# Summing layer 1's modulation products on VectorE inside layer 0's dense feed-forward

### What does this kernel compute?

```python
D_MODEL, SEQ, CTX_LEN, DEPTH, FF_DENSE = 1024, 256, 256, 2, 2816
sc, scc = silu(c), silu(c_ctx)                                # one row of 1024 each
m  = split(sc  @ ada_w[layer] + ada_b[layer], 6)              # ada_w[layer]: 1024 x 6144, f32, 24 MB
mc = split(scc @ ada_w[layer] + ada_b[layer], 6)
h = modulate(rmsnorm(x, nw[0]), m[0], m[1])                   # and hc from the context, with mc
y, yc = mixer(h, hc)                                          # layer 0: attention || DeltaNet, layer 1: attention || SSD
x = x + m[2] * rmsnorm(y, nw[1])
x = x + m[5] * rmsnorm(ffn(modulate(rmsnorm(x, nw[2]), m[3], m[4])), nw[3])
# ffn: layer 0 dense SwiGLU (1024 -> 2816 -> 1024), layer 1 top-2 of 8 experts
```

### What does the change do?

The 24 slots of layer 1 are gone from the in-projection and from attention. In their place GpSimd loads the same 24 MB in 48 pieces of 512 KB (128 x 1024) into two buffers, during steps 0 to 13 or so of the dense feed-forward; it loads a piece when DVE is done with the piece two before. DVE multiplies each piece by a conditioning scalar of each partition and adds it to a running sum, 64 operations on 128 x 1024, which form four units of 16. After feed-forward steps 2 to 13 it does 6, 5 and 5 of them in turn. In units 0 and 1 each piece serves two operations, in units 2 and 3 one. PE adds over the partitions with four f32 matmuls at the start of steps 6, 9, 12 and 15, each after a whole unit, and turns the rows at steps 10, 13 and 16. Bias, norm rows and gate rows go by GpSimd's queue too.

```diff
@@ groups, in-projection, attention @@
-        GROUPS = [(l, g) for l in range(2) for g in range(3)]
+        GROUPS = [(0, g) for g in range(3)]
...
-                    for p in range(1, 13)}
-        IN_STAGE, IN_TURN = {3: 1, 6: 2, 9: 3, 12: 4}, {4: 1, 7: 2, 10: 3, 13: 4}
...
+                    for p in range(1, 7)}
+        IN_STAGE, IN_TURN = {3: 1, 6: 2}, {4: 1, 7: 2}
...
-                  lambda dve, j: (gates_dve(dve, j), ada_dve_beside(dve, j)), bias_ready=(s_ncol, 4),
-                  pe_beside=ada_pe_beside, sp_beside=ada_sp_beside)
+                  gates_dve, bias_ready=(s_ncol, 4))
@@ the new job @@
+        HALF = ONE // 2
+        LAND, PART = [cut(0, HALF), cut(HALF, HALF)], [cut(2 * HALF, HALF), cut(3 * HALF, HALF)]
+        s_mod_w, s_mlu, s_mlb, s_mlp, s_mls, s_mlt, s_mlc1, s_mlg, s_mlo1 = [sem(f"mod1_w{i}") for i in range(2)], *(sem(f"mod1_{x}") for x in
+            ("part_summed", "bias_in", "product", "staged", "turned", "cols_made", "gates_made", "gates_stored"))
+        MOD_UNITS = [[(0, k, half, ((0, 0), (1, 1))) for k in range(KD)] for half in range(2)] + \
+                    [[(g, k, half, ((half, 0),)) for k in range(KD) for half in range(2)] for g in (1, 2)]
+        MOD_LOADS = [(u, *load) for u, unit in enumerate(MOD_UNITS) for load in unit]
+        MOD_OPS = [(u, q, k, part, v) for q, (u, g, k, half, uses) in enumerate(MOD_LOADS) for part, v in uses]
+        uses_through = [sum(op[1] <= q for op in MOD_OPS) for q in range(len(MOD_LOADS))]
+        UNIT_OPS = 2 * KD
+        MOD_STEPS = {2 + 3 * u + i: range(UNIT_OPS * u + a, UNIT_OPS * u + b) for u in range(4) for i, (a, b) in enumerate(((0, 6), (6, 11), (11, 16)))}
+        MOD_STAGE, MOD_COLS, MOD_PRODUCT = {9: 0, 12: 1, 15: 2}, {10: 0, 13: 1, 16: 2}, {6: 0, 9: 1, 12: 2, 15: 3}
+
...
+        def mod_pool(pool):
+            pool.wait_ge(s_otp, KD * T)
+            mod_load_bias(pool, 0)
+            for q, (u, g, k, half, _) in enumerate(MOD_LOADS):
+                if q >= 2:
+                    pool.wait_ge(s_mlu, uses_through[q - 2])
+                a = g * ONE + half * HALF
+                pool.dma_start(LAND[q % 2], adaw[1][:, k, a:a + HALF]).then_inc(s_mod_w[q % 2], 16)
+                if u >= 2 and (k, half) == (KD - 1, 1):
+                    pool.wait_ge(s_mls, g)
+                    if g == 2:
+                        mod_store_gates(pool, 1)
+                    mod_load_bias(pool, g)
+            mod_store_gates(pool, 2)
+            pool.wait_ge(s_mlo1, 64)
+            for which in range(2):
+                pool.dma_start(G[:, 2 + which, :], gate_dram[1, which, 0:1, :].to_broadcast([P, D])).then_inc(s_g_next, 16)
+
+        def mod_sums(dve, n):
+            for i in MOD_STEPS.get(n, ()):
+                u, q, k, part, v = MOD_OPS[i]
+                dve.wait_ge(s_mod_w[q % 2], 16 * (q // 2) + 16)
+                c = scP[:, k, v:v + 1]
+                if k == 0:
+                    if u:
+                        dve.wait_ge(s_mlp, u)
+                    dve.tensor_scalar(PART[part], LAND[q % 2], c, None, ALU.mult).then_inc(s_mlu, 1)
+                else:
+                    dve.wait_ge(s_mlu, i - 1)
+                    dve.scalar_tensor_tensor(PART[part], LAND[q % 2], c, PART[part], ALU.mult, ALU.add).then_inc(s_mlu, 1)
+
...
+        def mod_product(pe, u):
+            pe.wait_ge(s_mlu, UNIT_OPS * (u + 1))
+            if u >= 2:
+                pe.wait_ge(s_mlc1, u - 1)
+            for j in ((0, 1) if u == 0 else (2, 3) if u == 1 else range(4)):
+                for v in range(2 if u < 2 else 1):
+                    x = PART[v][:, (j % 2) * 512:(j % 2) * 512 + 512] if u < 2 else PART[j // 2][:, (j % 2) * 512:(j % 2) * 512 + 512]
+                    mm = pe.matmul(bank[7][32 * j:32 * j + 8, :], cst("eighth")[:, 7 - v:15 - v], x, start=(v == 0), stop=(v == 1 or u >= 2))
+            mm.then_inc(s_mlp, 1)
+
+        def mod_turn(pe, g):
+            pe.wait_ge(s_mls, g + 1)
+            for b in range(4):
+                mm = pe.transpose(bank[7][:, b * P:b * P + P], stage[:, b * P:b * P + P], ident)
+            mm.then_inc(s_mlt, 1)
+
@@ the last dense feed-forward block: SP, POOL, PE, DVE @@
-                load_gates(sp, (1, 2, 3, 5), s_g_far)
+                load_gates(sp, (1, 5), s_g_far)
...
-                        sp.wait_ge(s_otp, KD * T)
+                        sp.wait_ge(s_mlp, 4)
                         load_2(sp, 0)
...
                 scan_pool(pool)
-                pool.memset(abias[:, :], 0.0).then_inc(s_zr, 1)
                 o_roots(pool)
+                pool.memset(G[:, 4, 0:512], 0.0).then_inc(s_zr, 1)
+                mod_pool(pool)
                 d_roots(pool)
...
                 for n in range(2, NF):
+                    if n in MOD_PRODUCT:
+                        mod_product(pe, MOD_PRODUCT[n])
+                    if n in MOD_COLS:
+                        mod_turn(pe, MOD_COLS[n])
...
                 for n in range(NF):
                     split_13(n + 2)
+                    if n in MOD_STAGE:
+                        mod_stage(dve, MOD_STAGE[n])
                     dve.wait_ge(s_sl, n + 1)
                     dve.wait_ge(s_h3, n + 1)
                     dve.tensor_tensor(GT[n // 2][:, n % 2, :], sl[:, n % 2, :], bank[4 + n % 2][:, :], ALU.mult).then_inc(s_g, 1)
+                    if n in MOD_COLS:
+                        mod_cols(dve, MOD_COLS[n])
+                    mod_sums(dve, n)
```

More of the change, by code:

```diff
@@ L254, in build @@
         IN_SLOTS = {p: tuple(range(8 * ((p - 1) // 3) + 3 * ((p - 1) % 3), 8 * ((p - 1) // 3) + 3 * ((p - 1) % 3) + SLOTS_OF[(p - 1) % 3]))
-                    for p in range(1, 13)}
-        IN_STAGE, IN_TURN = {3: 1, 6: 2, 9: 3, 12: 4}, {4: 1, 7: 2, 10: 3, 13: 4}
[L257 to L280, removed]
+                    for p in range(1, 7)}
+        IN_STAGE, IN_TURN = {3: 1, 6: 2}, {4: 1, 7: 2}
+        IN_LOADS = {p: tuple(m + 3 for m in IN_SLOTS[p] if m + 3 < n_deferred) for p in IN_SLOTS}
         s_wi0 = [sem(f"in_w{i}") for i in range(3)]
@@ L515, in _ @@
                         load_in(sp, p + NWR)
-                    if p in (3, 6, 9):
+                    if p in (3, 6):
                         ada_close_group(sp, p // 3)
-                ada_close_group(sp, 4)
                 sp.wait_ge(s_misc, 96)
@@ L1301, in build @@
         s_wo = [sem(f"l0_out_w{k}") for k in range(KD)]
-        s_g_near, s_g_far = sem("gates_spread_out"), sem("gates_spread_later")
+        s_g_near, s_g_far, s_g_next = sem("gates_spread_out"), sem("gates_spread_later"), sem("gates_spread_for_layer1")
         s_p1, s_vn, s_pk, s_p2, s_se, s_st, s_tm, s_o0, s_oadd = (sem(f"scan_{x}") for x in
@@ new lines, in mod_load_bias @@
+        def mod_load_bias(pool, g):
+            for j in range(4):
+                a = g * ONE + j * 512
+                pool.dma_start(abias[32 * j:32 * j + 2, :], t["ada_b"][1:2, a:a + 512].to_broadcast([2, 512])).then_inc(s_mlb, 16)
+            if g in GATES:
+                half, i, _ = GATES[g]
+                for jj in range(2):
+                    j = 2 * half + jj
+                    pool.dma_start(anorm[32 * j:32 * j + 2, :], t["norm_w"][1, i:i + 1, jj * 512:jj * 512 + 512].to_broadcast([2, 512])).then_inc(s_mlb, 16)
@@ new lines, in mod_store_gates @@
+        def mod_store_gates(pool, g):
+            half, _, which = GATES[g]
+            pool.wait_ge(s_mlg, g)
+            for jj in range(2):
+                j = 2 * half + jj
+                pool.dma_start(gate_dram[1, which, :, jj * 512:jj * 512 + 512], stage[32 * j:32 * j + 2, :]).then_inc(s_mlo1, 16)
+        def mod_pool(pool):
[15 more added lines that the diff above has]
+                pool.dma_start(G[:, 2 + which, :], gate_dram[1, which, 0:1, :].to_broadcast([P, D])).then_inc(s_g_next, 16)
@@ new lines, in mod_stage, with mod_cols @@
+        def mod_stage(dve, g):
+            dve.wait_ge(s_mlp, g + 2)
+            dve.wait_ge(s_mlb, (64, 160, 256)[g])
+            if g == 2:
+                dve.wait_ge(s_mlo1, 32)
+            dve.tensor_tensor(stage[:, :], bank[7][:, :], abias[:, :], ALU.add).then_inc(s_mls, 1)
+        def mod_cols(dve, g):
+            dve.wait_ge(s_mlt, g + 1)
+            turned = bank[7][:, :].rearrange("p (m j c) -> p j m c", m=4, j=4)
+            for half, j in MODS[g]:
+                of = turned[:, 2 * half:2 * half + 2, :, :]
+                if j % 2 == 0:
+                    ins = dve.tensor_copy(modc[:, 1, j, :, :].rearrange("p (a m) v -> p a m v", a=2), of[:, :, :, 0:2])
+                else:
+                    w = cols[:, 0, (4 + j - 1) * 8:(4 + j) * 8].rearrange("p (a m) -> p a m", a=2)
+                    for v in range(2):
+                        ins = dve.scalar_tensor_tensor(modc[:, 1, j, :, v].rearrange("p (a m) -> p a m", a=2), of[:, :, :, v], 1.0, w, ALU.add, ALU.mult)
+            ins.then_inc(s_mlc1, 1)
+            if g in GATES:
```

(9 more changed lines are left out.)

### What did one profiled run look like?

How to read it: one execution, slowest core, us unless ns; L and a number is a source line. 1 busy time by engine, 2 the same in 40 slices (tenths; PEclk the granted TensorE clock), 3 DMA queues, 4 the chain that set the end, 5 groups by cost and what they waited for, 6 DMA issues and landing times. The chain is left out here.

```text
span 2158.0 us, 25862 instructions
## 1 busy us (share of the span) xinstructions
PE 2031.9 (94%) x10598; PEld 1664.2 (77%) x10598; DVE 1394.3 (65%) x1327; ACT 1168.7 (54%) x1349; POOL 204.7 (9%) x225
## 2 busy tenths in 40 slices
PE   5999898999999999989787999999999999999994
PEld 3667558997888888878576788888888888888883
DVE  3741375336422232458673888989888898888884
ACT  4211264544522222352544777877777787778773
POOL 0101205511100000008021000000000000000001
PEclk9999999999999999999987999999999999999997
DMA  8677400022474423230024999999999999999993
GB/s 338 250 282 268 166 29 1 1 73 65 140 253 134 117 78 117 78 119 20 21 98 164 363 378 384 378 381 377 383 381 382 381 380 386 380 383 371 378 380 139
DMA packets 246643, 507.06 MB, mean 235 GB/s; under 512 B 12142, under 2 KB 81063, under 8 KB 240119
## 3 DMA queue, kind: packets, MB, share of 16 engines
q1 hardware_dynamic: 242816, 491.08, 62.8%
q0 software_dynamic: 3456, 14.16, 1.7%
q10 hardware_dynamic: 247, 0.09, 0.0%
HBM read 485.34 MB, written 19.96 MB: 234 GB/s over the span
## 5 line engine op out<-in xcount | busy, mean ns | idle before, releaser
L136 DVE TENSOR_TENSOR arena_r<-arena,arena_r 128x2048 fp32r<-128x2048 f32 (+1 forms) x432 | 916.9, 2134 | 337.1 <-ACT arena_r L132 335.7
L132 ACT ACTIVATE arena_r<-arena 128x2048 fp32r<-128x2048 f32 (+1 forms) x432 | 769.3, 1791 | 290.1 <-DMA arena<-in_moe_w 197.9
L2718 PE MATMUL bank<-arena_r,gate_rows_r 128*128 128x512 f32 x896 | 350.0, 391 | 0.0
L141 PE MATMUL bank<-hT_r,arena_r 128*128 128x512 f32 (+3 forms) x696 | 266.5, 383 | 4.5 <-DVE catT_r L136 4.5
L2716 PE MATMUL bank<-arena_r,arena_r 128*128 128x512 f32 x672 | 267.2, 398 | 0.9 <-DVE arena_r L136 0.9
L142 PE MATMUL bank<-catT_r,arena_r 128*128 128x512 f32 (+3 forms) x696 | 263.7, 379 | 0.0
L143 PE MATMUL bank<-hT_r,arena_r 128*128 128x512 f32 (+3 forms) x696 | 263.5, 379 | 0.0
L2717 PE MATMUL bank<-arena_r,arena_r 128*128 128x512 f32 x672 | 261.5, 389 | 0.0
L2718 PEld LDWEIGHTS bank<-arena_r,gate_rows_r 128*128 128x128 f32 x896 | 168.6, 188 | 36.2
L2747 PE MATMUL bank<-arena_r,hT_r 128*128 128x512 f32 x448 | 176.0, 393 | 1.8 <-DVE catT_r L2844 1.4
L2749 PE MATMUL bank<-arena_r,catT_r 128*128 128x512 f32 x448 | 174.4, 389 | 0.0
(11 more groups left out here) (417 smaller groups left out, 2844.3 us busy)
## 6 DMA issues: line engine op xcount, KB each, us to landing
arena<-in_moe_w SPq DMA_DIRECT2D x336, 1024.0 KB, 6.3
gate_rows<-in_ada_w SPq DMA_DIRECT2D x40, 1024.0 KB, 8.0
arena<-in_ffn_w SPq DMA_DIRECT2D x44, 512.0 KB, 5.2
arena<-in_ev_w_in SPq DMA_DIRECT2D x14, 1024.0 KB, 5.4
arena<-in_ffn_w SPq DMA_DIRECT2D x11, 1024.0 KB, 4.9
arena<-in_od_w_in SPq DMA_DIRECT2D x9, 1024.0 KB, 5.2
arena<-in_ada_w SPq DMA_DIRECT2D x8, 1024.0 KB, 14.4
expert_rows_in<-ada_bias_rows SPq DMA_DIRECT2D x8, 1024.0 KB, 7.3
```

The lines of the kernel that those rows point to most:

```text
L132: return act.activation(rounded(hi), v, ACT.Copy)
L136: return dve.tensor_tensor(rounded(v), v, rounded(hi).bitcast(F32), ALU.subtract)
L141: pe.matmul(acc, xh_, wh_, start=start, stop=False)
L2718: mm = pe.matmul(out_bank, lo, wh[:, k, :], start=False, stop=(kk == KD - 1))
```

### How fast was the old version?

| | us |
|---|---|
| median of 3 runs | 2155.88 (2151.56 to 2158.13) |
| the profiled execution, its own time | 2159.86 |
| its span | 2158.0 |
| PE busy | 2031.9 (94%) |
| DVE busy | 1394.3 (65%) |
| ACT busy | 1168.7 (54%) |
| POOL busy | 204.7 (9%) |
| 40 loads of ada_w into the ring, 1024 KB each, median to landing | 8.0 |

### Faster or slower?

New time over old: 1.0165, so slower.

The changed kernel takes 2189.59 us, the median of 4 runs (2186.75 to 2195.2), beside 2155.22 us for the kernel before in the same comparison. The ratio is 1.0165, with a 95% interval of 1.0142 to 1.0188: 34 us slower.

A forecast was written before the change was run, and what follows sets the result against it. PE was taken to bound the in-projection and the feed-forward, where DVE's sums, held by loads through two buffers, would delay it. The sum was 2156 - 26 + 41 = 2171 us, with a range of 2143 to 2198 us.

The forecast's parts named there:

- a gain of 26 us where slots leave PE: In-projection and attention: removed slots save some 17 us plus about 3 us of weight waits, and perhaps 6 us in attention.
- a loss of 41 us in the feed-forward: Dense feed-forward: DVE's sums wait for loads, losing 31 us in six steps and perhaps 10 us in units 0 and 1.
- DVE's own work takes all 130 us of PE's twelve steps: Feed-forward: 64 operations at 1.38 us take 88 us, plus 36 us of the steps' own and 6 us staging.
- the six steps in which each piece serves one operation (units 2 and 3) lose 31 us: Feed-forward, one operation per load: a step takes 16 us instead of 10.8, so six such steps lose 31 us.
- the assumption that the first two pieces of each step are there when DVE comes to them: Feed-forward, units 2 and 3: only operations after a step's first two were charged the load pace of about 3 us.
- The pace between the later pieces, 3 us: Feed-forward, units 2 and 3, two buffers: each operation after a step's first two costs about (4.5 + 1.4)/2 = 3 us.
- units 0 and 1 lose only 10 us: Feed-forward: these units use each piece twice and lose perhaps 10 us while row clearing competes.
- PE's products are mostly hidden in DVE's delay: Feed-forward: PE's sixteen small matmuls, 6 us if exposed, are mostly hidden in the delay of about 41 us.
- PE takes each unit by a blocking wait: Feed-forward: PE waits for each unit, so DVE's delay lands in the end time, about 41 us.
- loads landing in 3 us could turn the sign, to 2136 us: Feed-forward: DVE's 130 us just fit, only PE's 6 us are added; chance of faster by over 0.3% was 0.22.

### Why the prediction had the direction right and the size wrong

I predicted 2171 us, as a gain of 26 us where slots leave PE and a loss of 41 us in the feed-forward. Measured were 2189.6 us: the gain was about 21 us and the loss 55 us, so the loss is the term that was mis-sized most. Its cause was forecast rightly, as DVE's waits for its pieces; the step that failed is which pieces DVE waits for. The main cause of the slowdown is that DVE, which PE follows in the feed-forward, waits for the pieces of layer 1's matrix with only two landing buffers: it waits for 70 us of 183 us. With four buffers, the same loads and the same work, the kernel took 2151.9 us, 37.7 us less than the changed kernel and a little faster than the kernel before (2156.3 us). Of these 37.7 us, 32.9 lie between steps 1 and 21 of the feed-forward in the traces.

- **That taking 24 slots off PE gains about 26 us: nearly right.** With the 24 slots left out and nothing put in their place the kernel took 2135.5 us beside 2156.3 us, a gain of 21 us (interval 17 to 27 us by the ratio). Of the 26 us, 20 were forecast for the in-projection and 6 for attention. In the traces of the kernel before and of the changed one, attention started 21.2 us earlier and the feed-forward another 7.4 us; with the slots only left out it was 20.8 and 2.6 us. The first part was thus right, the second is too small to be judged.
- **That DVE's own work takes all 130 us of PE's twelve steps: it fits, with room to spare.** I estimated 1.38 us for one scalar-tensor-tensor on 128x1024; 56 of them took 1.28 us each. The eight multiplications by a scalar took 0.75 us each. DVE was busy for 112 us in twelve steps, which PE does in 130. With only the first two pieces loaded and all 64 operations kept, PE was busy for 149.73 of 150 us, and the kernel took 2145.4 us. The Trainium skill, "VectorE: DVE Perf Modes", section "The TRN2 errata", gives (N+151)/0.96 ns for an f32 addition of two tensors, an estimate of 1.22 us at N = 1024. The trace's 1.28 us, for a scalar-tensor-tensor, is 5% above. The same page's section "The perf-mode tier table" gives an f32 operation with a scalar the 2x mode and one on two tensors 1x. In the trace 0.75 us beside 1.28 us is a factor of 1.7, so it agrees with a faster mode.
- **That the six steps in which each piece serves one operation (units 2 and 3) lose 31 us and the six in which it serves two (units 0 and 1) lose 10: the mis-sized term.** By the starts of DVE's gated products, a step of units 2 and 3 took (750.75 - 647.82)/6 = 17.2 us on DVE, not 16, against 10.88 us of PE: 38 us. In units 0 and 1 it took (647.82 - 568.00)/6 = 13.3 us: 14.5 us. Together 52.2 us stood where I had put 41. The step that failed is the assumption that the first two pieces of each step are there when DVE comes to them. The second piece's load is issued only when the last operation of the step before ends, and DVE's own 3 us are shorter than its trip. Over the six steps DVE waited for these first two pieces for 8.0 us, which the prediction had put at nothing and which is more than the 7 us missing there. The pace between the later pieces, 3 us, was right: 670.45, 673.65, 676.47 and 679.17 us are the starts of four operations in a row. The prediction worked it out from a trip of 4.5 us where its own rows gave 5.2 to 5.9; the pieces took 4.6 us in the median, so here luck helped.
- **That units 0 and 1 lose only 10 us: short by 4.5.** DVE waited for pieces for 25.8 us in them. The DMA engines' share was 0.98 from 568 to 598 us and 0.96 from 598 to 614 us, and the 13 pieces issued from 540 to 620 us took 5.4 us in the median to land, beside 4.6 us for all 48. The longest wait for one piece, 6.1 us, lies there. Four buffers still took out all of DVE's waiting for pieces up to 614 us.
- **That PE's products are mostly hidden in DVE's delay: right by the steps, and yet they cost.** PE stopped seven times for DVE, 34 us in all. The last product came 748.6 us into the run, after which nothing waited for pieces any more. After a stop the chip granted a lower clock: a product's eight records took 1.06 us each and 3.6 us together in the first two units, and with four buffers, where PE does not stop there, 0.59 us each and 1.9 us together. The steps of the feed-forward add up to 54.9 us, 2.7 us more than DVE's delay: 34.0 us of stops, 13.9 us of products and turns, and 7 us that are left, which I put down to the feed-forward's own matmuls after a stop (records of 0.63 us in place of 0.39).
- **That PE takes each unit by a blocking wait and so gets all of DVE's delay: right, but the waits are not the cause.** With products, turns, staging and columns left out, the loss in the feed-forward was still 45 of the 55 us and the kernel took 2176.9 us, because DVE also splits the weights that PE multiplies, in the same queue.
- **That loads landing in 3 us could turn the sign, to 2136 us: it did not happen.** The pieces landed in 4.6 us. That shorter waits turn the sign is shown another way: four buffers gave a kernel faster by 4 us, and one that waits for no piece after the first two took 2145.4 us, 11 us faster, not 20.

By the medians the time divides as follows. From 2135.5 us with nothing of the work done, DVE's and PE's part with no reloads adds 10 us. Another 6.5 us come with the loads through four buffers. The remaining 37.7 us come with two buffers instead of four. The 10 us are not well divided. In the traces steps 1 to 21 grow by 13.8 us, and step 1 ends 6 us earlier, which the edit does not explain. Of the 13.8 us, 7.5 fall in the six steps with a product or turn that PE does not stop for (1.2 to 2.1 us for a product, 0.5 us for a turn), and 6.3 in the step of the last turn, with its stop of 2.8 us and the lower clock behind it.

### What carries over to other kernels?

Work moved to an engine that has idle time must be costed by the time of one trip of its data, not by its busy time alone. With `b` buffers in turn, a piece comes about every (issue + landing + use)/b. By the medians this is an estimate of (0.5 + 4.6 + 1.3)/2 = 3.2 us against 1.3 us of work, and 2.7 to 3.2 us were seen in a row of pieces. The time between two bursts of such work must be costed too: the first pieces of a burst are only there if it is longer than their trip. The Trainium skill, "DMA: Bandwidth & Descriptors", section "Anatomy of one DMA", puts about 2 us of each transfer down to a fixed cost that no size removes. No run here separates it, but 512 KB at the 253 GB/s of this stretch is 2.1 us, less than half of the 4.6 us seen. When an engine's queue also holds the work that the bounding engine needs next, each wait in it is passed on; more buffers are then worth more than a faster operation.

### What did the runs show of the hardware?

With four buffers the median landing of a piece rose from 4.6 to 6.6 us while DMA busy share rose from 0.82 to 0.92 (568 to 716 us in both), so more loads in flight meant longer trips, and part of what the extra buffers won was paid back; they still cut DVE's wait for pieces by three quarters, from 70 to 17.5 us. The source line in the four-buffer kernel and its landing (min, median, max):

```profile
L1668 POOL DMA_DIRECT2D arena<-in_ada_w x24: 527/530/564, 540.4 to 694.1; - x24
L1668 POOL DMA_DIRECT2D gate_rows<-in_ada_w x24: 527/530/530, 541.5 to 704.6; - x24
...
DMA to landing us min/median/max: 4.1/6.6/8.5
```

I had also not expected PE's granted clock to fall after waits of only 4 to 6 us: it was 0.77 from 660 to 675 us, with a stop of 6.2 us, and 0.83 from 686 to 706 us, with one of 6.4 us, after which the product's records took 1.06 us and not 0.59. That is the lower level, 1.2 GHz, for part of the stretch. Behind the stop at 667 us the feed-forward's matmuls had records of 0.63 us up to 670.5 us and of 0.39 us from 670.9 us on, so a stop costs PE more than the wait itself. The last stop, of 0.5 us, was hardly followed by longer records: the four of the turn took 0.66 us together, against 1.11 us after the long stops.
